# Rotary exchange of halves on VectorE during the z projection, and first attention scores between the memory products

### Which function is being tuned?

```python
z = x @ w_in          # q 16x64 | k 4x64 | v 4x64 | pooling input 512 | memory query 4x64 | gates 3x1024
def _partial_rope(x, pos):               # first 16 of the 64 dims of each head of q and k
    half = ROPE_DIM // 2                 # 8
    cos, sin = ...                       # by position and frequency
    x1, x2 = xr[..., :half], xr[..., half:]
    rot = jnp.concatenate([x1 * cos - x2 * sin, x2 * cos + x1 * sin], axis=-1)
    return jnp.concatenate([rot, x[..., ROPE_DIM:]], axis=-1)
o_a = _swa_prompt(q, k, v, sinks)        # scores of 128-row blocks, softmax with sinks, values
mk, mv = mem_prompt @ w_mem_k, mem_prompt @ w_mem_v      # 256 memory tokens
```

### What was edited?

The sine table is multiplied by a sign for each row, made from the row sums of the permutation. VectorE multiplies z by it (`turned`), exchanges the partitions of the product within each 32 by a stream shuffle, and adds it (`rotated`). These are done two tiles at a time behind the splits of the z pieces 6 and 7, of the value piece, and behind the split of the first memory piece. All rotations leave TensorE; `memory(0,0)`, `memory(0,1)`, `scores(0)`, `memory(1,0)`, `memory(1,1)`, `scores(1)` now follow one another there. On VectorE the split of the second memory piece, N_M+1, moves from between the rotations to behind `scaled(0)` and `row_max(0)`. The VectorE loop over the z pieces is unrolled.

```diff
@@ -106,7 +106,8 @@
         pstate = at("pstate", OAL + 12480, [NS * PST, 512])
         pext = at("pext", OAL + 14528, [P, 4, NS, PST + 1])
 
-        rtmp = [at(f"rtmp{s}", OAL + 8320 + s * 2080, [P, T]) for s in range(2)]
+        rtmp = [at(f"rtmp{s}", OC + s * 2080, [P, T]) for s in range(2)]
+        sgn = at("sgn", TAIL + 6496, [P, 1])
 
         v = at("v", VV, [P, NB + 1, NKV * HD])
         mkv = at("mkv", VV + 5120, [P, 2, 512])
@@ -257,7 +258,7 @@
         z_even, z_out = sem("z_even"), sem("z_out")
         v_out, mkv_out, mkt_ps, mkt_out = sem("v_out"), sem("mkv_out"), sem("mkt_ps"), sem("mkt_out")
         v_ps, pads = sem("v_ps"), sem("pads")
-        rot_ps, rot_mul, rot_cos, roped = sem("rot_ps"), sem("rot_mul"), sem("rot_cos"), sem("roped")
+        rot_mul, rot_shf, rot_cos, roped = sem("rot_mul"), sem("rot_shf"), sem("rot_cos"), sem("roped")
         row_ps, row_out, rows_sent = sem("row_ps"), sem("row_out"), sem("rows_sent")
         st_ps, st_out, pool_step, pooled_in = sem("st_ps"), sem("st_out"), sem("pool_step"), sem("pooled_in")
         mix_ps, mix_hi, mix_lo = sem("mix_ps"), sem("mix_hi"), sem("mix_lo")
@@ -320,6 +321,8 @@
         WARM = 8
 
         ROT = (ZK, ZK + 1) + tuple(range(ZQ, ZQ + 8))
+        HALF = HD // 8
+        SWAP = [p + HALF if p < HALF else p - HALF if p < 2 * HALF else p for p in range(32)]
 
         NKT = 4 + NS
         S_T1, S_T2, S_PV = 5, 7, 8
@@ -1149,19 +1152,6 @@
                                      pooled[:, g, h * TH:h * TH + TH], start=True, stop=True)
                 last.then_inc(mix_ps, 1)
 
-            def rotate(r):
-
-                if r < 2:
-                    pe.wait_ge(mix_hi, r + 3)
-                    pe.wait_ge(mix_lo, r + 3)
-                else:
-                    pe.wait_ge(rot_mul, r - 1)
-                for h in range(2):
-                    last = pe.matmul(ps[:, 2 * (r % 2) + h, 0:TH], con[:, C_ROT:C_ROT + P],
-                                     z[:, ROT[r], h * TH:h * TH + TH], start=True, stop=True)
-                last.then_inc(rot_ps, 1)
-
-
             pe.wait_ge(con_in, 96)
             mix(0)
             mix(1)
@@ -1181,9 +1171,6 @@
                 if b == 0:
                     mix(2)
                     mix(3)
-                else:
-                    rotate(b - 1)
-            rotate(NB)
 
             pe.wait_ge(roped, 2)
             pe.wait_ge(v_out, 3)
@@ -1208,12 +1195,6 @@
                                 for k in range(4)], start=j == 0, stop=j == 1)
                 if m == 1:
                     last.then_inc(piece_used, 1)
-
-            for j, m in ((0, 0), (0, 1), (1, 0)):
-                memory(j, m)
-                if j == 0:
-                    rotate(NB + 1 + 2 * m)
-                    rotate(NB + 2 + 2 * m)
 
 
             A, B = N_G % 2, (N_G + 1) % 2
@@ -1315,7 +1296,6 @@
             def sample_keys(n):
 
                 if n == 0:
-                    pe.wait_ge(rot_mul, 10)
                     pe.wait_ge(win_in, 16)
                 else:
                     pe.wait_ge(kt_ok, n)
@@ -1416,10 +1395,13 @@
                 if i == M_OUT and q == KD - 1:
                     last.then_inc(sm_ps, 1)
 
-            pe.wait_ge(rot_mul, 9)
+            pe.wait_ge(mix_hi, 4)
+            pe.wait_ge(mix_lo, 4)
             pe.wait_ge(roped, 6)
+            memory(0, 0)
+            memory(0, 1)
             scores(0)
-            rotate(9)
+            memory(1, 0)
             memory(1, 1)
             scores(1)
             fill(0)
@@ -1763,37 +1745,53 @@
                 ve.wait_ge(xt_hi, KD + 2 + m)
                 ve.tensor_tensor(mtlo[:, 2 * m:2 * m + 2, :], ps[:, 4 + m, :].rearrange("p (k m) -> p k m", k=2),
                                  mthi[:, 2 * m:2 * m + 2, :].bitcast(F32), ALU.subtract).then_inc(xt_lo, 1)
-            with ve.Fori(1, ZP // 2 - 1) as i:
-                for j in range(2):
-                    split(2 * i + j + 2, j, PW)
+            ve.wait_ge(con_in, 96)
+            ve.tensor_reduce(sgn[:, :], con[:, C_ROT:C_ROT + P], AX.X, ALU.add).then_inc(prep, 1)
+            ve.wait_ge(prep, 1)
+            ve.tensor_scalar(con[:, C_SIN:C_SIN + T], con[:, C_SIN:C_SIN + T], sgn[:, 0:1], None, ALU.mult).then_inc(prep, 1)
+            ve.tensor_scalar(nsink[:, :], prm[:, 0:17], -1.0, None, ALU.mult).then_inc(prep, 1)
+
+            def turned(r):
+
+                t, w = ROT[r], rtmp[r % 2]
+                ve.wait_ge(z_out, t + 1)
+                if r == 0:
+                    ve.wait_ge(prep, 2)
+                if r > 1:
+                    ve.wait_ge(roped, r - 1)
+                ve.tensor_tensor(w[:, :], z[:, t, :], con[:, C_SIN:C_SIN + T], ALU.mult).then_inc(rot_mul, 1)
+                ve.wait_ge(rot_mul, r + 1)
+                ve.stream_shuffle(w[:, :], w[:, :], SWAP).then_inc(rot_shf, 1)
+
+            def rotated(r):
+
+                ve.wait_ge(rot_shf, r + 1)
+                ve.wait_ge(rot_cos, r + 1)
+                ve.tensor_tensor(z[:, ROT[r], :], z[:, ROT[r], :], rtmp[r % 2][:, :], ALU.add).then_inc(roped, 1)
+
+            def rotate_two(r):
+                turned(r)
+                turned(r + 1)
+                rotated(r)
+                rotated(r + 1)
+
+            for n in range(4, ZP):
+                split(n, n % 2, PW)
+                if n >= 6:
+                    rotate_two(2 * (n - 6))
             split(N_V, 0, PW)
-            ve.wait_ge(con_in, 96)
-            ve.tensor_scalar(nsink[:, :], prm[:, 0:17], -1.0, None, ALU.mult).then_inc(prep, 1)
+            rotate_two(4)
+            rotate_two(6)
             for k in range(4):
                 ve.wait_ge(mix_hi, k + 1)
                 ve.scalar_tensor_tensor(halves(oblo[:, k, :]), pair(k % 2), prm[:, Q_PSC + k:Q_PSC + k + 1],
                                         halves(obhi[:, k, :].bitcast(F32)), ALU.mult, ALU.subtract).then_inc(mix_lo, 1)
             split(N_M, 1, PW)
-
-
-            def rotated(r, t):
-                s = r % 2
-                ve.wait_ge(rot_ps, r + 1)
-                ve.tensor_tensor(halves(rtmp[s][:, :]), pair(s), halves(con[:, C_SIN:C_SIN + T]), ALU.mult)\
-                  .then_inc(rot_mul, 1)
-                ve.wait_ge(rot_mul, r + 1)
-                ve.wait_ge(rot_cos, r + 1)
-                ve.tensor_tensor(z[:, t, :], z[:, t, :], rtmp[s][:, :], ALU.add).then_inc(roped, 1)
-                if r == 4:
-                    split(N_M + 1, 0, PW)
-                if r == 5:
-                    ve.wait_ge(roped, 2)
-                    ve.wait_ge(pads, 1)
-                    ve.tensor_copy(kns[:, :, :], z[:, ZK:ZK + 2, SEQ:T]).then_inc(qs_ok, 1)
-
-            for r in range(9):
-                rotated(r, ROT[r])
-            ve.wait_ge(prep, 1)
+            rotate_two(8)
+            ve.wait_ge(roped, 2)
+            ve.wait_ge(pads, 1)
+            ve.tensor_copy(kns[:, :, :], z[:, ZK:ZK + 2, SEQ:T]).then_inc(qs_ok, 1)
+            ve.wait_ge(prep, 3)
 
 
             def scaled(g):
@@ -1922,12 +1920,13 @@
                 ve.wait_ge(hi_split, N_F + f + 1)
                 if f:
                     ve.wait_ge(prod_ps, 2 * f)
+                else:
+                    ve.wait_ge(lo_split, N_M + 2)
                 ve.tensor_tensor(flo[:, :], fraw[f % 2][:, :], fhi[:, :].bitcast(F32), ALU.subtract).then_inc(lo_split, 1)
 
             scaled(0)
             row_max(0)
-            rotated(9, ROT[9])
-
+            split(N_M + 1, 0, PW)
             ve.wait_ge(roped, 10)
             for r in range(2):
                 last = ve.tensor_copy(qsp[64 * r:64 * r + 64, :, r, :, :],
@@ -2446,8 +2445,7 @@
                 gp.tensor_tensor(pooled[:, g, :], src[:, 0:T], z[:, ZU + g, :], ALU.subtract).then_inc(pooled_in, 1)
                 gp.wait_ge(pooled_in, g + 1)
             for r, t in enumerate(ROT):
-                gp.wait_ge(z_out, ZT)
-                gp.wait_ge(rot_ps, r + 1)
+                gp.wait_ge(rot_mul, r + 1)
                 gp.tensor_tensor(z[:, t, :], z[:, t, :], con[:, C_COS:C_COS + T], ALU.mult).then_inc(rot_cos, 1)
 
             for g, (kind, b, h) in enumerate(groups):
```

### What does the profiler show before the change?

One profiled execution on the slowest core, in us unless ns is written; L12 is line 12 of the kernel. 1 busy time (PEld: TensorE's weight loads), 2 busy tenths in 40 slices (PEclk: granted clock), 3 DMA queues, 4 the chain that ended last, 5 costly groups with the idle time before them and its releaser, 6 DMA issues.

```text
span 882.2 us, 13922 instructions
## 1 busy us (share of the span) xinstructions
PE 834.8 (95%) x5436; PEld 736.3 (83%) x5436; DVE 528.1 (60%) x709; ACT 435.6 (49%) x578; POOL 165.6 (19%) x145
## 2 busy tenths in 40 slices
PE   8999998999999899999999995699999999999994
PEld 7999997878878899999998774587888888888882
DVE  4311248554456253333336335589999999999976
ACT  4322232555554432222224114277888788877864
POOL 0194024221222100000000244401121112111102
PEclk9999999999999999999999997599999999999997
DMA  9422202821022032222225156799999999999973
GB/s 326 149 76 95 95 26 75 315 88 49 25 97 91 1 132 89 89 89 89 90 95 178 43 192 219 270 419 397 399 400 392 382 401 401 397 377 402 399 202 97
DMA packets 38287, 179.80 MB, mean 204 GB/s; under 512 B 3935, under 2 KB 11775, under 8 KB 24126
## 3 DMA queue, kind: packets, MB, share of 16 engines
q1 hardware_dynamic: 32630, 159.22, 47.4%
q0 software_dynamic: 5600, 19.99, 8.1%
q10 hardware_dynamic: 16, 0.03, 0.0%
HBM read 164.65 MB, written 16.89 MB: 206 GB/s over the span
## 4 chain that ended last, share of the span: by engine, by line
PE 88%; DVE 6%; DMA 2%; issue 1%; ACT 1%; SPq 0%; DVEq 0%; POOL 0%; POOLq 0%; ACTq 0%
PE ps L1224 7%; PE ps L1605 7%; PE ps L1225 7%; PE ps L1606 7%; PE ps L1226 6%; PE ps L1607 6%; PE ps L1086 4%; PE ps L1087 4%; PE ps L1088 4%; PE ps L1632 3%; PE ps L1634 3%; PE ps L1633 3%; PE ps L1240 2%; PE ps L1242 2%; PE ps L1241 2%; PE ps L1312 2%
## 5 line engine op out<-in xcount | busy, mean ns | idle before, releaser
L2111 DVE TENSOR_TENSOR elo<-eraw,ehi 128x2048 fp32r<-128x2048 f32 x96 | 218.0, 2290 | 25.8 <-ACT ehi L909 23.9
L909 ACT ACTIVATE ehi<-eraw 128x2048 fp32r<-128x2048 f32 x96 | 183.0, 1916 | 27.4 <-PE ps L1607 16.2
L1605 PE MATMUL ps<-ehi,xethi 128*128 128x512 f32 x256 | 103.1, 403 | 3.7 <-issue 2.4
L1606 PE MATMUL ps<-ehi,xetlo 128*128 128x512 f32 x256 | 100.9, 394 | 0.0
L1607 PE MATMUL ps<-elo,xethi 128*128 128x512 f32 x256 | 100.8, 394 | 0.0
L1224 PE MATMUL ps<-xhi,whi 128*128 128x260 f32 x256 | 73.7, 288 | 0.0
L1086 PE MATMUL ps<-xhi,whi 128*128 128x260 f32 x256 | 72.3, 283 | 0.0
L1087 PE MATMUL ps<-xhi,wlo 128*128 128x260 f32 x256 | 72.3, 282 | 0.0
L1225 PE MATMUL ps<-xhi,wlo 128*128 128x260 f32 x256 | 72.2, 282 | 0.0
L1226 PE MATMUL ps<-xlo,whi 128*128 128x260 f32 x256 | 72.2, 282 | 0.0
L1088 PE MATMUL ps<-xlo,whi 128*128 128x260 f32 x256 | 72.1, 282 | 0.0
(11 more groups left out here) (382 smaller groups left out, 2089.7 us busy)
## 6 DMA issues: line engine op xcount, KB each, us to landing
eraw<-w_gate_in SPq DMA_DIRECT2D x32, 1024.0 KB, 19.8
eraw<-w_up_in SPq DMA_DIRECT2D x32, 1024.0 KB, 20.1
eraw<-w_down_in SPq DMA_DIRECT2D x32, 1024.0 KB, 21.8
raw<-wz_in SPq DMA_DIRECT2D x7, 1024.0 KB, 5.3
late<-wm_in SPq DMA_DIRECT2D x8, 896.0 KB, 4.5
late<-wm_in SPq DMA_DIRECT2D x7, 704.0 KB, 4.0
fraw<-wm_in SPq DMA_DIRECT2D x8, 512.0 KB, 3.5
late<-wo_in SPq DMA_DIRECT2D x4, 1024.0 KB, 4.9
```

What stands on the lines that cost most here:

```text
L909: ac.activation(ehi[s % 3][:, :], eraw[s][:, :], ACT.Copy).then_inc(ehi_ok, 1)
L1605: pe.matmul(ps[:, bank, :], hi[:, k, :], ehi[s[j]][:, w], start=k == 0, stop=False)
L1606: pe.matmul(ps[:, bank, :], lo[:, k, :], ehi[s[j]][:, w], start=False, stop=False)
L2111: ve.tensor_tensor(elo[s % 3][:, :], eraw[s][:, :], ehi[s % 3][:, :].bitcast(F32), ALU.subtract)\
```

### How fast was the old version?

| | us |
|---|---|
| median of 3 runs | 888.07 |
| lowest, highest | 882.83, 888.77 |
| span of the profiled execution | 882.2 |
| TensorE busy in it | 834.8 (95%) |
| VectorE busy | 528.1 (60%) |
| ScalarE busy | 435.6 (49%) |
| GpSimd busy | 165.6 (19%) |

### Did it help?

Faster: a run takes 1.0% less time than it did.

| | before | after |
|---|---|---|
| median of 12 runs, us | 888.81 | 880.14 |
| lowest, highest, us | 882.83, 893.46 | 876.71, 883.33 |
| ratio (95% interval) | | 0.9896 (0.9873 to 0.992) |
| span of the profiled execution, us | 882.2 | 875.0 |

The kernel became faster by 1.04%, about 9.2 us (7.1 to 11.3). The predicted 882.0 us lies 1.9 us off the median. Both traces shown here have 0.970 and come from the shorter executions of their kernel.

What follows compares the result with a forecast made beforehand. TensorE was taken to set the pace from the end of the z projection to the first gate product. -8.8 - 3.1 + 5.0 + 0.8 = -6.1 us, carried to the end, gave 882.0 us, 8 times in 10 between 875.0 and 887.5.

Steps and rivals of the forecast that it cites:

- ten pairs of products: TensorE, end of z projection to first gate product: removing ten rotations at 0.88 us each saves 8.8 us, all on the path.
- the rotations fit into VectorE's idle time: VectorE stands idle 63.8 us before nine splits, 7.1 us each, so the pairs fit and should not delay z.
- The way to slower that the prediction feared most: GpSimd's cosine multiplications stretch pairs well beyond 7.1 us; TensorE waits about 4 us at three places: 894 us; over 1% slower 0.05.
- the estimated 3.6: VectorE: two multiplications, two shuffles and two additions of 520 columns, 0.6 us each, make a pair about 3.6 us.
- the wait that the new place of the split makes on TensorE: Before memory(1,0), TensorE waits for scaling 1.2 us, row maximum 1.2, split 2.34 and handoffs: 5.0 us.
- The term that was mis-sized: VectorE's row maximum after the first scores, put at 1.2 us within TensorE's 5.0 us wait.
- the slow first gate product of before: Half-rate products after the old flo wait, 0.21 us instead of 0.12, should recur after the new wait at about the same cost.
- 3.1 us that TensorE would no longer wait: TensorE's idle time before the change: 0.6 us for the rotations' multiplications and 2.5 us for the first flo split, both saved.
- the end of the flo wait: Flo split, 1.24 us, hides behind two memory products in the new order, ending TensorE's 2.5 us wait.
- A new wait for the eviction of the last values: TensorE: eviction of the last values, so far covered by a rotation, may show with up to 0.8 us.
- The chances: Whole kernel's time: 0.20 faster by over 1%, 0.75 within 1%, 0.05 slower by over 1%.

### Why was the prediction right?

Two things changed: the ten rotations left TensorE's queue for VectorE, and the order around the first scores became another, above all on VectorE, where the split of the second memory piece now stands behind the scaling and row maximum of these scores. Measured: 888.81 to 880.14 us, ratio 0.9896.

**Main cause.** TensorE sets the time from the end of z to the first gate product (busy for 40.6 of 43.0 us), and ten pairs of products, one for each rotation, left its queue. Put back unread into the changed kernel, they took this stretch from 37.9 to 46.9 us and the ratio to the kernel before to 1.0029 (1.0005 to 1.0053). The prediction priced them at 0.88 us each, 8.8 us. TensorE's busy time in the stretch fell by 7.3 us (40.6 to 33.3) although products at a lower clock added 1.8, so the pairs were worth 9.1 us.

**VectorE's share is free.** The prediction said that the rotations fit into VectorE's idle time before the weight splits, 7.1 us each. They do: TensorE was busy for all of 60.0 to 108.3 us, and 52.4 us of 63.8 us idle time before nine splits were left. The way to slower that the prediction feared most, a pair of rotations well beyond 7.1 us, did not come. A pair took 5.3 us rather than the estimated 3.6: the estimate took every operation at the split's rate per column, 0.6 us, while a multiplication took 0.69, the shuffle 0.77, and a multiplication beside a running one of GpSimd 1.3.

**What the order gives back.** The prediction named the wait that the new place of the split makes on TensorE, and put it at 5.0 us. It is 4.0 us. The term that was mis-sized is the row maximum: 1.2 us was read from the chain of the kernel before, where it ran beside a GpSimd multiplication; without one it took 0.18 us. After that wait TensorE's granted clock fell, which cost 1.8 us over the memory products; the prediction had this at the same cost as the slow first gate product of before, and that is nearly so (about 1.2 us there, 0.2 in the transposes behind it). With the split put back alone, the stretch falls to 32.2 us and the time is 875.23 us; with the first scores back too, so that only the rotations have moved, it is 32.4 us long and the time 873.78 us, ratio 0.9836 (0.9803 to 0.9868). The new order alone on the kernel before makes it slower, 1.0035 (1.0014 to 1.0055). So the order is no part of the gain; it costs the change about a third of what the rotations bring by the ratios (1.04% left of 1.64%), and 4.8 of 11.5 us by the traces from the first mixing product to the end.

**The waits that ended.** The prediction counted 3.1 us that TensorE would no longer wait, for the rotations' multiplications and for flo, the low part that a gate product needs. Of this, 0.6 us of wait for flo belongs to a later gate product and is still there; 2.4 us ended. The prediction gave the end of the flo wait to the new order, because the flo split then hides behind two memory products. That step was wrong: with the rotations moved and the old order kept, TensorE came to the first gate product without a wait as well. Before, the last rotation stood ahead of the flo split on VectorE, with 1.4 us of its own and a GpSimd multiplication beside which the row maximum took 1.2 us instead of 0.2; without the rotation both are gone. A new wait for the eviction of the last values, so far covered by a rotation, cost 0.6 us of the 0.8 allowed.

**The sum.** Up to the first gate product, -9.1 (products) - 2.4 (waits that ended) + 4.0 (wait for the split) + 0.6 (wait for the values) + 1.8 (clock) = -5.1 us, as the traces show (43.0 to 37.9). The first gate product at full clock takes 1.2 us less, a new wait for the cached keys 0.5 us more, and from the first mixing product to the end the two traces differ by 6.7 us (773.4 to 766.7), where 6.1 were predicted. That the sum comes so close is in part luck: the wait for the split was put 1.0 us too high and the waits that end 0.7 us too high, and these two errors nearly cancel. The timed 9.2 us (7.1 to 11.3) are more than both. The chances had faster by over 1% at one in five and within 1% at three in four; the measured ratio, 1.04% faster, stands at that boundary. The other 2 us seem to lie in which executions of the kernel before were timed: nineteen later ones have a median of 886.12 us, 6.0 us above the changed kernel's 880.14, and where the mean granted clock was 0.970 the spans were 881.3 to 882.8 us before and 874.9 to 875.0 after, 6.3 to 7.9 us apart. This is not shown for the twelve of the ratio, whose clocks are not on record. One thing more varied in six traces: the first mixing product started between 108.3 and 112.0 us; part of that is a clock that fell in the first 20 us in two of them.

### What carries over to other kernels?

Work that an idle engine can do during a long TensorE stage is worth its full TensorE time, if the trace shows the idle time stage by stage and the hand-over falls before anyone waits. When the order around it changes too, look at each split on the feeding engine: the one that the next product needs must not stand behind a chain that hangs on TensorE's last product. And read a short operation's price from an instance with the same neighbours: 1.2 us beside a running GpSimd multiplication was 0.18 us without it.

### What was not expected of the hardware?

- Some VectorE operations stretch while GpSimd multiplies. A 520-column multiplication of z by the sine took 0.69 us alone and 1.26 to 1.32 us beside it. The old multiplication, with one input from PSUM, did not: it took 0.69 us at 142.18 us in the kernel before, in the midst of a GpSimd multiplication (142.11 to 143.42). The row maximum of the same kernel, four elements wide, started at 146.79 us and took 1.17 us; GpSimd ran in the same time, as the timelines show, and both ended together at about 147.95:

```profile
142.18 0.69 DVE L1782 TENSOR_TENSOR rtmp<-ps,con 128x520 f32<-128x520 f32 x1
142.11 1.31 POOL L2451 TENSOR_TENSOR z<-z,con 128x520 f32<-128x520 f32 x1 [0.42 <-PE ps L1160]
146.79 1.17 DVE L1823 TENSOR_SCALAR stat<-stat 128x4 f32<-128x4 f32 x1
146.63 1.31 POOL L2451 TENSOR_TENSOR z<-z,con 128x520 f32<-128x520 f32 x1 [3.21 <-PE ps L1160]
```

The Trainium skill, GPSIMD Engine Reference, section Specifications, says that GpSimd shares its SBUF interfaces with VectorE and that they contend when the VectorE instruction has two SBUF inputs or runs in a mode that uses both ports; the trace agrees, 0.69 against 1.32 us for two inputs. Why the row maximum, with one small tile as input, was caught too is not shown; in the run with the new order alone it took 1.25 us, again beside a GpSimd multiplication and ending with it.

- The stream shuffle of 520 float32 columns took 0.75 to 0.77 us, whatever GpSimd did. The Trainium skill, VectorE: DVE Perf Modes, section The perf-mode tier table, gives it about 2400 ns for 2048 bf16 elements and names the same rate for float32. By the column that is an estimate of 0.61 us for 520; the trace has 0.15 us more.
- Part of a gain was handed back by the clock far from the change. With the split put back, the changed kernel's attention ended about 6 us earlier, and the same three waits of 0.9 to 1.0 us that had left the granted clock at 1.00 now came with 0.63 in the 4 us window of the last two and 0.52 in the next; the rest of the program took 2.7 us longer. The trace with the rotations alone has the same fall (605.1 us), the other four do not. As executions of one kernel differ in their granted clock too, that the earlier arrival is the cause is not shown.
